# Scaling the sample states and spreading v: from ScalarE to GpSimd in a two-layer hybrid kernel

### What is the reference?

```python
wts = jnp.exp(log_w - m_new[..., None])
decay = jnp.exp(b_last + m - m_new)
c_new = decay[..., None, None] * c + jnp.einsum('bhs,bhsk,bhsv->bhkv', wts, k, v)
...
num = jnp.einsum('bhts,bhsv->bhtv', s, v) + w_prev[..., None] * jnp.einsum('bhtk,bhkv->bhtv', q, c)
```

### What was edited?

`scale_c` and `spread_v` move from ScalarE (eight copies of 128 columns each) to GpSimd (one multiplication of 1,024 columns each). `vd` has one buffer instead of two, so the spread of a head waits for both outer products of the head before. GpSimd issues both two steps ahead of a head's first outer product.

```diff
--- before.py
+++ after.py
@@ -216,8 +216,6 @@
 VALUES_AT = [s + 5 for s in SCORES_AT]
 ML_AT = [43 + 2 * h for h in range(4)]
 OUTER_AT = [44, 45, 46, 47, 50, 51, 52, 53]
-SCALE_AT = [40, 41, 49, 51]
-SPREAD_AT = [43, 44, 47, 48]
 NUMS_AT = [OUTER_AT[2 * h + 1] + 1 for h in range(4)]
 
 
@@ -329,6 +327,7 @@
         assert o <= zone["cache_k_rows"][0]
         prod = at("prod", [P, 2, T], zb)
         squares = at("squares", [P, 2, T], zb + 2 * T)
+        vd = at("vd", [STACK, NS, P], zone["cache_v_rows"][0], F32R)
         dk_pad = at("dk_pad", [P, NH_M, 3, 32], zone["conv_lo"][0])
         v_pad = at("v_pad", [P, NH_M, 3, 32], zone["conv_lo"][0] + 96 * NH_M)
         conv_rows = at("conv_rows", [HIST, C_CONV], zone["scores"][0])
@@ -367,7 +366,6 @@
         dw_b = at("dw_b", [P, NH_M, 2 * NS], o); o += 2 * NH_M * NS
         c_prompt = at("c_prompt", [P, NH_M, P], o); o += W_M
         assert o <= zone["cache_k_rows"][0]
-        vd = [at(f"vd{i}", [STACK, NS, P], zone[z][0], F32R) for i, z in enumerate(("cache_v_rows", "ml_lo"))]
         n_rows = at("n_rows", [36, P], zone["km_rows"][0])
         conv_std = at("conv_std", [P, 2, T], zone["km_rows"][0] + P)
         o = zone["o_sig"][0]
@@ -1027,7 +1025,7 @@
                     else:
                         pe.wait_ge(c_new, value("c_new", l, i))
                     mm(work[3][:, 0:512], dk_stack[:, h * P:(h + 1) * P],
-                       vd[h % 2][:, 4 * half:4 * half + 4, :].rearrange("p b v -> p (b v)"), start=True, stop=True).then_inc(outer_done, 1)
+                       vd[:, 4 * half:4 * half + 4, :].rearrange("p b v -> p (b v)"), start=True, stop=True).then_inc(outer_done, 1)
 
                 def nums_sample(h):
 
@@ -1370,25 +1368,6 @@
                     go(dk_stack[:, :], work[2][0:STACK, :], ACT.Copy).then_inc(sk_rows_ready, 1)
                     go(v_stack[:, :], work[3][0:STACK, :], ACT.Copy).then_inc(sk_rows_ready, 1)
 
-                def scale_c(h):
-
-                    act.wait_ge(c_in[h % 2], value(f"c_in{h % 2}", l, 16 * (h // 2 + 1)))
-                    act.wait_ge(dk_ready, value("dk_ready", l, 1))
-                    for b in range(NS):
-                        c = c_head[h % 2][:, b, :]
-                        o = go(c, c, ACT.Copy, scale=dw_b[:, h, NS + b:NS + b + 1])
-                    o.then_inc(c_scaled, 1)
-
-                def spread_v(h):
-
-                    act.wait_ge(sk_lo_ready, value("sk_lo_ready", l, 2))
-                    if h >= 2:
-                        act.wait_ge(outer_done, value("outer_done", l, 2 * h - 2))
-                    v = v_stack[:, h * P:(h + 1) * P].bitcast(F32)
-                    for b in range(NS):
-                        o = go(vd[h % 2][:, b, :], v, ACT.Copy, scale=con("eye32", STACK)[:, b:b + 1])
-                    o.then_inc(vd_ready, 1)
-
                 def exp_decay(h):
                     act.wait_ge(decay_arg, value("decay_arg", l, 3 * h + 3))
                     go(decay_d[:, 0:416], decay_d[:, 0:416], ACT.Exp, scale=-1.0).then_inc(decay_ready, 1)
@@ -1505,14 +1484,8 @@
                     if n == 42:
                         take_ml_rows(2)
                         take_sample_ml()
-                    if n in SCALE_AT:
-                        scale_c(SCALE_AT.index(n))
-                    if n in SPREAD_AT[:1]:
-                        spread_v(0)
                     if n - 1 in ML_AT:
                         exp_decay(ML_AT.index(n - 1))
-                    if n in SPREAD_AT[1:]:
-                        spread_v(SPREAD_AT.index(n))
                     if n - 3 in ML_AT:
                         take_nums(ML_AT.index(n - 3))
                     if n == 52:
@@ -1586,6 +1559,22 @@
                         pool.wait_ge(rotated, value("rotated", l, i + 1))
                         tt(q, q, con("cos"), ALU.mult).then_inc(rope_cos, 1)
 
+                def scale_c(h):
+
+                    pool.wait_ge(c_in[h % 2], value(f"c_in{h % 2}", l, 16 * (h // 2 + 1)))
+                    pool.wait_ge(dk_ready, value("dk_ready", l, 1))
+                    c = c_head[h % 2][:, :, :]
+                    tt(c, c, dw_b[:, h, NS:2 * NS].unsqueeze(2).to_broadcast([P, NS, P]), ALU.mult).then_inc(c_scaled, 1)
+
+                def spread_v(h):
+
+                    if h == 0:
+                        pool.wait_ge(sk_lo_ready, value("sk_lo_ready", l, 2))
+                    else:
+                        pool.wait_ge(outer_done, value("outer_done", l, 2 * h))
+                    tt(vd[:, :, :], v_stack[:, h * P:(h + 1) * P].bitcast(F32).unsqueeze(1).to_broadcast([STACK, NS, P]),
+                       con("eye32", STACK)[:, 0:NS].unsqueeze(2).to_broadcast([STACK, NS, P]), ALU.mult).then_inc(vd_ready, 1)
+
                 def pad_samples():
 
                     pool.memset(dk_pad[:, :, :, :], 0.0).then_inc(pads_zero, 1)
@@ -1611,6 +1600,9 @@
                         total_conv()
                     if n == 53:
                         total_conv_squares()
+                    if n + 2 in OUTER_AT[0::2]:
+                        scale_c(OUTER_AT.index(n + 2) // 2)
+                        spread_v(OUTER_AT.index(n + 2) // 2)
                     if n == 57:
                         gate_nums()
 
```

### What does the profiler show before the change?

How to read it: one execution, slowest core, us unless ns; L and a number is a source line. 1 busy time by engine, 2 the same in 40 slices (tenths; PEclk the granted TensorE clock), 3 DMA queues, 4 the chain that set the end, 5 groups by cost and what they waited for, 6 DMA issues and landing times.

```text
span 1127.6 us, 19468 instructions
## 1 busy us (share of the span) xinstructions
PE 1057.4 (94%) x7894; PEld 1000.7 (89%) x7894; DVE 779.8 (69%) x1457; ACT 572.8 (51%) x1069; POOL 34.9 (3%) x49
## 2 busy tenths in 40 slices
PE   5999989989898999999979999999898989999997
PEld 3989879878798999999979897897787989999996
DVE  4587986744697778766566788765348867887663
ACT  3545563646644656553344555463374445665432
POOL 0020000002100000000000200000020000000000
PEclk9999999989899999999989999998799989999998
DMA  9654535363445665555576463462453547765561
GB/s 259 152 131 124 131 104 148 89 167 88 129 150 149 186 210 169 174 167 177 149 190 151 119 147 98 113 169 75 123 148 116 163 116 227 205 176 175 176 181 46
DMA packets 318498, 168.21 MB, mean 149 GB/s; under 512 B 25174, under 2 KB 317334, under 8 KB 318218
## 3 DMA queue, kind: packets, MB, share of 16 engines
q1 hardware_dynamic: 318266, 165.83, 53.9%
q10 hardware_dynamic: 144, 1.14, 0.3%
HBM read 160.45 MB, written 9.71 MB: 151 GB/s over the span
## 4 chain that ended last, share of the span: by engine, by line
PE 70%; DVE 15%; ACT 7%; issue 4%; DMA 3%; SPq 0%; DVEq 0%
PE ps_tile L846 14%; PE ps_tile L847 13%; PE ps_tile L848 13%; PE work L846 7%; PE work L848 7%; PE work L847 7%; DVE w_lo L1647 5%; DMA w_raw<-in_w_in 3%; ACT w_hi L1218 2%; DVE uc L1747 1%; PE work L1064 1%; PE work L1066 1%; ACT scores L1343 1%; PE work L1071 1%; DVE c_head L1945 1%
## 5 line engine op out<-in xcount | busy, mean ns | idle before, releaser
L1647 DVE TENSOR_TENSOR w_lo<-w_raw,w_hi 128x1024 fp32r<-128x1024 f32 (+1 forms) x288 | 342.8, 1195 | 132.0 <-ACT w_hi L1218 131.5
L1218 ACT ACTIVATE w_hi<-w_raw 128x1024 fp32r<-128x1024 f32 (+1 forms) x288 | 295.2, 1027 | 129.1 <-DMA w_raw<-in_w_ffn_down 68.0
L846 PE MATMUL ps_tile<-h_hi,w_hi 128*128 128x280 f32 (+2 forms) x944 | 285.9, 303 | 10.3 <-DVE h_lo L1657 10.2
L847 PE MATMUL ps_tile<-h_lo,w_hi 128*128 128x280 f32 (+2 forms) x944 | 278.3, 295 | 0.0
L848 PE MATMUL ps_tile<-h_hi,w_lo 128*128 128x280 f32 (+2 forms) x944 | 277.9, 294 | 0.0
L846 PEld LDWEIGHTS ps_tile<-h_hi,w_hi 128*128 128x128 f32 (+1 forms) x944 | 181.4, 192 | 16.8 <-issue 13.8
L847 PEld LDWEIGHTS ps_tile<-h_lo,w_hi 128*128 128x128 f32 (+1 forms) x944 | 181.0, 192 | 1.2
L848 PEld LDWEIGHTS ps_tile<-h_hi,w_lo 128*128 128x128 f32 (+1 forms) x944 | 180.3, 191 | 0.6
L846 PE MATMUL ps_tile<-xg_hi,w_hi 128*128 128x280 f32 (+1 forms) x368 | 107.5, 292 | 7.4 <-DVE x L1704 7.4
L1747 DVE SCALAR_TENSOR_TENSOR uc<-u_pad,vec,uc 128x272 f32<-128x272 f32 x240 | 108.9, 506 | 0.1
L848 PE MATMUL ps_tile<-xg_hi,w_lo 128*128 128x280 f32 (+1 forms) x368 | 107.1, 291 | 0.0
(11 more groups left out here) (336 smaller groups left out, 1932.1 us busy)
## 6 DMA issues: line engine op xcount, KB each, us to landing
w_raw<-in_w_in SPq DMA_DIRECT2D x98, 512.0 KB, 3.9
w_raw<-in_w_ffn_gate SPq DMA_DIRECT2D x44, 512.0 KB, 3.9
w_raw<-in_w_ffn_up SPq DMA_DIRECT2D x44, 512.0 KB, 3.9
w_raw<-in_w_ffn_down SPq DMA_DIRECT2D x32, 512.0 KB, 3.6
w_raw<-in_w_out SPq DMA_DIRECT2D x16, 512.0 KB, 3.6
w_raw<-in_w_ffn_down SPq DMA_DIRECT2D x14, 384.0 KB, 3.1
w_raw<-in_w_in SPq DMA_DIRECT2D x20, 256.0 KB, 3.7
c_head<-in_state_mlstm_c SPq DMA_DIRECT2D x8, 512.0 KB, 5.3
```

The source lines that it names most:

```text
L846: mm(out, hi[:, k, :], a_hi[:, k0 + k, f:T], start=first, stop=False, skip_group_check=True)
L847: mm(out, hi[:, k, :], a_lo[:, k0 + k, f:T], start=False, stop=False, skip_group_check=True)
L1218: go(h, r, ACT.Copy).then_inc(w_hi_ready, 1)
L1647: tt(lo, r, h.bitcast(F32), ALU.subtract).then_inc(w_split[n % SLOTS], 1)
```

### What were the times without the change?

| what | before |
|---|---|
| median of 3 runs (lowest to highest) | 1136.84 us (1129.65 to 1137.58) |
| the profiled execution | 1129.65 us, span 1127.6 us |
| mean granted TensorE clock | 0.961 |
| TensorE busy | 1057.4 us (94%) |
| VectorE busy | 779.8 us (69%) |
| ScalarE busy | 572.8 us (51%), 1069 instructions |
| GpSimd busy | 34.9 us (3%), 49 instructions |
| chain that ended last, by engine | TensorE 70%, VectorE 15%, ScalarE 7%, issue 4%, DMA 3% |

### Faster or slower?

Run time went up by 0.62%.

The changed kernel took 1141.93 us (median of 20 runs, 1136.01 to 1149.37), the kernel before 1135.36 us (median of 20). The ratio is 1.0062 with a 95% interval of 1.0044 to 1.0081: 0.6% slower, about 7 us. In the profiled executions the span went from 1127.6 to 1135.2 us, 7.6 us more, so the two traces show a difference of the right size.

The account below looks back on a forecast made before the run. The prediction took TensorE, busy 94% of the span, to set the time. Gains of 1.6 us in layer 0, 2.4 in layer 1 and about 0.5 in each made 5 us off 1136.8: 1132 us, range 1124 to 1142.

Parts of the forecast that it names:

- The expected gain: TensorE's waits for the head's sums and earlier state sums: 1.6 us back in layer 0, 2.4 in layer 1, about 0.5 each.
- vector work "that stays": At TensorE's 4.5 us wait for the state sums (L1945): most came from vector work and weight loads that stay.
- GpSimd's speed: For the 16 moved operations: 1,024 elements should take 3 to 6 us, taken as 4 us, from adds of 280 elements.
- One buffer instead of two: Each spread of v waits for the head before's second outer product; spread and scale still fit between the products.
- The convolution totals: Begun at 265.28 us before, pushed about 3 us later by the last spread; their reader on TensorE barely notices.
- The way to the other side: GpSimd takes 6 us an operation, TensorE gets data late, the clock drops: 16 us lost, 5 gained, 1148 us.
- The 50 us of ScalarE: Small copies leaving ScalarE, 64 scaling c_head and 64 spreading v, 50 us in all; little of it on the path.

### Why was the prediction wrong?

The forecast was 1132 us, 5 us below the kernel before; the changed kernel took 1141.93 us, 7 us above it. That this still lies just inside the stated range of 1124 to 1142 us is luck, as the cost that brought it there was in no term.

The main cause of the measured time is that GpSimd's spread of v for the first head and its scaling of `c_head` for the second, which read SBUF, held up VectorE's convolution taps (multiply and add, both data inputs in SBUF). Four taps took 5.03 us instead of 1.74, in both layers. They stand in VectorE's program order ahead of the first state sum, for which TensorE then waited 3.42 us instead of 0.52 in layer 0, and 3.79 instead of 1.09 in layer 1. With only these two operations of each layer replaced by fills (which write and don't read) the kernel took 1127.39 us; with the change as it is, 1141.93. The kernel before, with such reads added on GpSimd and nothing else changed, took 1148.22 us.

By the Trainium skill ("SBUF — State Buffer", section "Who interferes with whom") a VectorE instruction with two SBUF inputs contends with a GpSimd instruction that reads SBUF, not with one that only writes it, and the second to start is blocked until the first has finished. The runs agree on what contends: reads of 2.1 us held the taps by 1.6 to 1.8 us each, fills of the same tiles did not (four taps in 1.74 us). On who is blocked they agree in part: the first held tap started at 208.50 us, behind the spread of 208.13, and ended 0.30 us after it; but by the profile's start times a spread of 219.26 us was held up by taps that started behind it, from 219.48 us on.

Point by point:

- **The expected gain was real, larger than forecast, and was not received.** The prediction took 4 of its 5 us from one wait: TensorE's products for the prompt waited 6.0 us for ScalarE, which was busy spreading v. With GpSimd only writing, that wait was 2.1 us, so 3.9 us came back, and the whole kernel took 1126.77 us, 0.75% less than before (an interval of 0.5 to 1.0%, 5.5 to 11.6 us). In the changed kernel the wait stayed at 5.4 us, now for VectorE's `decay_d`: its path goes through a `w_hi` of ScalarE that waited 4.19 us for its weights, and that load is queued behind the store of the second head's state. In layer 0 the store went out at 245.61 us (240.90 before), and the load right behind it:

```profile
245.61 0.38 SPq L669 DMA_DIRECT2D out<-c_head  x1
246.03 2.00 SPq L727 DMA_DIRECT2D w_raw<-in_w_in  x2
```

- **The step that failed: vector work "that stays".** The prediction put most of the wait for the state sums down to vector work that stays, and so gave it a fixed duration. Its count stayed, its duration did not: VectorE was busy 16.2 us longer with the same instructions. The sum had no term for what GpSimd does to VectorE; measured, it is 1.65 us for each of two GpSimd operations ahead of the first state sum, in each layer.
- **GpSimd's speed was read wrongly from a row that showed the contention.** The prediction took 0.83 to 1.70 us for an add of 280 elements as a range of speed, scaled both by length to 3 to 6 us, and took 4 us for 1,024 elements. Unheld operations took 1.9 to 2.2 us. So the scaling was off as well: 0.83 us, which nothing held, came out at 3 us. The add of 1.70 us started at 265.28, beside VectorE's `w_lo`, also with two SBUF inputs, which ran from 265.13 to 266.34 us; it was most likely held, not slow. By the Trainium skill ("GPSIMD Engine Reference", section "3.1 Elementwise — side-by-side cycle accounting") an add of 2,048 elements takes 4497 ns, so an estimate for 1,024 is 2.2 us; the trace agrees.
- **The trace of before already had the price.** While GpSimd multiplied for the rotary embedding (operations of about 1.0 us), VectorE's four taps took 3.85 us there instead of 1.73, 0.5 us more for each tap (VectorE, then GpSimd, kernel before):

```profile
75.01 1.73 DVE L1747 SCALAR_TENSOR_TENSOR uc<-u_pad,vec,uc 128x272 f32<-128x272 f32 x4
76.66 1.22 DVE L1647 TENSOR_TENSOR w_lo<-w_raw,w_hi 128x1024 fp32r<-128x1024 f32 x1
77.79 3.85 DVE L1747 SCALAR_TENSOR_TENSOR uc<-u_pad,vec,uc 128x272 f32<-128x272 f32 x4
```

```profile
77.34 4.00 POOL L1587 TENSOR_TENSOR qa_t<-qa_t,const 128x280 f32<-128x280 f32 x4 [76.23 <-PE work L884]
```

- **One buffer instead of two: rightly held harmless.** Two buffers gave 1145.61 us, no gain; and with one buffer, the same waits and GpSimd only writing, the kernel took 1126.77 us.
- **The convolution totals: rightly held harmless.** They came later (274.52 us for 265.28, of which the stage as a whole accounts for 7.6), and TensorE, which reads them at 279.85, had no wait for them.
- **The way to the other side had the wrong mechanism.** It was priced as a slow GpSimd that reaches TensorE late. GpSimd was fast enough. The loss came through VectorE, which TensorE waits for, and the clock then added to it, as that scenario had said: after the 3.42 us wait, 30 matmuls took 8.7 us instead of 5.6. The clock's price did not grow with the wait. In two layers of eight traces, TensorE's stretch from the first head's second outer product to the second head's first took 10.4 to 10.5 us at a granted clock of 1.00 in the five cases with a wait of 0.15 to 0.52 us ahead of it, and 13.3 to 15.9 us at 0.59 to 0.74 in the eleven with 1.09 to 5.59 us. Layer 1, the kernel before (wait 1.09 us) and the kernel in which GpSimd only writes (0.50 us), the same 69 matmuls (stretch, its us, busy us of TensorE, weight loads, VectorE, ScalarE, GpSimd; clock, DMA share, GB/s):

```profile
764.20:779.00 14.80, 14.77 (x69) 11.46 (x69) 6.38 (x15) 1.86 (x4) 0.00 (x0) 0.65 0.25 67
```

```profile
764.50:774.90 10.40, 10.31 (x69) 8.41 (x69) 6.44 (x15) 1.52 (x3) 1.90 (x2) 1.00 0.19 52
```

  So part of the gain beyond the forecast can be this stretch, which the sum of waits left out; the rest of that gain stays open. The share of the clock is read from the traces; no run set it apart from the wait.
- **The two layers differ.** Counted from the first outer product of the first head to that of the fourth, layer 0 lost 7.0 us (its lag behind the kernel before grew from 0.6 to 7.6 us) and layer 1 lost 1.0 (6.9 to 7.9), in one trace of each kernel. In layer 1 the kernel before had already had a first wait of 1.09 us with the lower clock behind it (14.9 us for that stretch, 15.9 after), and its wait of 4.26 us for ScalarE shrank to 2.60, which paid for part of the new loss.
- **The 50 us of ScalarE** were a sum of single durations, which overlap; its busy time fell by 36.7 us. This did not enter the sum.

### What carries over to other kernels?

Before work goes to GpSimd, look at what VectorE does beside it: if those instructions have two inputs in SBUF and stand on the path, each GpSimd operation that reads SBUF can add to them its own length less one of them (1.65 us for one of 2.1 us here, 0.5 us for one of 1.0 us in the rotary embedding). A trace often has such a pair already; compare VectorE's duration there with the same instruction alone, and distrust a spread in GpSimd's durations as a spread of speed. If the work must go there, one wait can be worth more than a buffer: holding one of the two operations until the critical VectorE instruction was through took the kernel from 1141.93 to 1136.56 us. That is only level with the kernel before; no kernel tried here that does all the work is faster than it.

### What did the runs show of the hardware that was not expected?

Who holds whom is not settled by who starts first. Between two GpSimd operations back to back VectorE got one tap in, so two operations cost two holds. In the other direction GpSimd could be kept out by a whole row of VectorE instructions: the spread that started at 219.26 us took 4.42 us where it takes 2.1 alone, and ended 1.75 us after the last of them, the `w_lo` that ended at 221.93. GpSimd and VectorE in the changed kernel:

```profile
219.26 4.42 POOL L1575 TENSOR_TENSOR vd<-v_stack,const 72x1024 fp32r<-72x1024 f32 x1 [6.87 <-PE work L1027]
```

```profile
219.07 1.72 DVE L1739 SCALAR_TENSOR_TENSOR uc<-u_pad,vec,uc 128x272 f32<-128x272 f32 x4
220.72 1.21 DVE L1639 TENSOR_TENSOR w_lo<-w_raw,w_hi 128x1024 fp32r<-128x1024 f32 x1
```

It did not always go that way. In the kernel with the first head's spread and the second head's scaling as fills, the same spread (the second head's) started 0.20 us after the first tap of its row (0.19 above), went through in 2.04 us, and the four taps took 3.36. The traces don't show what decides it.

The instruction that is held can be a small one: a VectorE product of 32 elements that took 0.21 us alone in the kernel before took 1.91 us beside GpSimd's first scaling, which ran for 1.91 us from 194.44:

```profile
194.50 1.91 DVE L1906 TENSOR_TENSOR small<-vec,dw_b 128x32 f32<-128x32 f32 x1
```
